# Weight splits moved around three hand-overs: before the samples' maximum, around the attention rows' low part, and beside the last merging

**Profiler page.** One profiled execution on the slowest core, in us unless ns is written; L12 is line 12 of the kernel. 1 busy time (PEld: TensorE's weight loads), 2 busy tenths in 40 slices (PEclk: granted clock), 3 DMA queues, 4 the chain that ended last, 5 costly groups with the idle time before them and its releaser, 6 DMA issues.

```text
span 2796.3 us, 57432 instructions
## 1 busy us (share of the span) xinstructions
PE 2739.5 (98%) x22129; PEld 2637.0 (94%) x22129; DVE 1869.0 (67%) x3592; ACT 1248.8 (45%) x2136; POOL 671.0 (24%) x544
## 2 busy tenths in 40 slices
PE   9999989989999999999999999999999999999999
PEld 9999957878878999999999999999999999999999
DVE  6578546545464667588886444446888888888875
ACT  5444323032334445455455444444444444444463
POOL 4200003000000014000778788760111111111110
PEclk9999969988999999999999999999999999999999
DMA  7555415645776577746777777787666666666643
GB/s 258 184 182 182 156 67 201 240 174 201 280 266 244 180 251 268 274 158 203 205 204 204 204 204 204 203 237 243 227 226 225 226 226 226 227 226 226 227 166 122
DMA packets 168191, 589.23 MB, mean 211 GB/s; under 512 B 53618, under 2 KB 86658, under 8 KB 115474
## 3 DMA queue, kind: packets, MB, share of 16 engines
q1 hardware_dynamic: 104098, 539.96, 54.9%
q0 software_dynamic: 45936, 26.37, 5.3%
q10 hardware_dynamic: 18048, 21.50, 2.2%
HBM read 543.50 MB, written 44.27 MB: 210 GB/s over the span
## 4 chain that ended last, share of the span: by engine, by line
PE 96%; DVE 2%; DMA 1%; ACT 1%; issue 0%; SPq 0%; POOL 0%; DVEq 0%; POOLq 0%; ACTq 0%
PE ps L658 28%; PE ps L659 28%; PE ps L660 28%; PE ps L898 1%; PE ps L738 1%; PE ps L1006 1%; PE ps L722 1%; PE ps L1043 1%; DMA arena<-in_vx 1%; PE ps L883 1%; PE ps L714 1%; PE ps L1051 1%; PE ps L1185 1%; DMA arena<-in_wd 0%; PE ps L1149 0%
## 5 line engine op out<-in xcount | busy, mean ns | idle before, releaser
L463 DVE TENSOR_TENSOR split<-arena,split 128x512 fp32r<-128x512 f32 x1632 | 1196.2, 738 | 724.2 <-ACT split L458 716.0
L458 ACT ACTIVATE split<-arena 128x512 fp32r<-128x512 f32 x1632 | 1026.2, 631 | 1280.8 <-PE ps L660 1273.1
L658 PE MATMUL ps<-split 128*128 128x264 f32 x4224 | 1213.8, 287 | 14.8 <-DVE split L463 13.5
L659 PE MATMUL ps<-split 128*128 128x264 f32 x4224 | 1203.7, 285 | 0.0
L660 PE MATMUL ps<-split 128*128 128x264 f32 x4224 | 1202.7, 285 | 0.0
L658 PEld LDWEIGHTS ps<-split 128*128 128x128 f32 x4224 | 802.5, 190 | 38.2 <-issue 26.8
L659 PEld LDWEIGHTS ps<-split 128*128 128x128 f32 x4224 | 803.1, 190 | 0.6
L660 PEld LDWEIGHTS ps<-split 128*128 128x128 f32 x4224 | 799.0, 189 | 0.0
L658 PE MATMUL ps<-rounded,split 128*128 128x264 f32 x2304 | 655.8, 285 | 5.9 <-DVE split L463 5.9
L659 PE MATMUL ps<-rounded,split 128*128 128x264 f32 x2304 | 655.9, 285 | 0.0
L660 PE MATMUL ps<-rounded,split 128*128 128x264 f32 x2304 | 652.1, 283 | 0.0
(11 more groups left out here) (345 smaller groups left out, 1562.0 us busy)
## 6 DMA issues: line engine op xcount, KB each, us to landing
arena<-in_wd SPq DMA_DIRECT2D x279, 1024.0 KB, 5.0
arena<-in_vd SPq DMA_DIRECT2D x128, 1024.0 KB, 4.8
arena<-in_kx SPq DMA_DIRECT2D x64, 512.0 KB, 4.7
gates<-arena ACTq DMA_DIRECT2D x32, 528.0 KB, 3.2
acts<-arena SPq DMA_DIRECT2D x32, 528.0 KB
arena<-acts SPq DMA_DIRECT2D x32, 528.0 KB, 5.8
arena<-gates SPq DMA_DIRECT2D x32, 528.0 KB, 6.8
arena<-in_vx SPq DMA_DIRECT2D x32, 512.0 KB, 6.7
```

What stands on the lines that cost most here:

```text
L458: nc.scalar.activation(ckh(q), at(WR + (s % 4) * D_MODEL + q * QW, QW), ACT.Copy).then_inc(hi_ready, 1)
L463: nc.vector.tensor_tensor(ckl(q), at(WR + (s % 4) * D_MODEL + q * QW, QW), as_f32(ckh(q)), ALU.subtract).then_inc(lo_ready, 1)
L658: mm(out, wh, xh, start=start, stop=False)
L659: mm(out, wh, xl, start=False, stop=False)
```

**Starting point.**

| what | value |
|---|---|
| time, median of 3 runs | 2800.17 us (2795.47 to 2803.03) |
| the profiled execution's own time | 2797.98 us |
| its span in the profile | 2796.3 us |
| mean granted clock of TensorE | 0.978 of full |
| TensorE matmul busy | 2739.5 us (98%) |
| VectorE busy | 1869.0 us (67%) |
| ScalarE busy | 1248.8 us (45%) |
| GpSimd busy | 671.0 us (24%) |
| TensorE's share of the chain of waits that ended last | 96% |

**Reference program.**

```python
def merge_branches(proj, o_fox, o_gdn, lw):
    ga = jax.nn.sigmoid(proj[..., OFF_GATE:OFF_GATE + D_MODEL])
    gb = jax.nn.sigmoid(proj[..., OFF_GATE + D_MODEL:N_IN])
    m = ga * (o_fox @ lw['w_up_fox']) + gb * (o_gdn @ lw['w_up_gdn'])
    return m @ lw['w_out']
...
# block_sample: o_fox = fox_sample(...) is a softmax over 1024 cached keys and the own one
        pr = jax.nn.softmax(s, axis=-1).astype(va.dtype)
        return jnp.einsum('hqk,khd->qhd', pr, va)
...
    x = x + merge_branches(proj, o_fox, gdn_output(o_g, z, lw), lw)
```

**Patch.** In three places instructions change their place in the lists of ScalarE and VectorE, and one wait on TensorE is cut into sixteen.

- The first gate unit's four high parts stand on ScalarE ahead of the samples' exponentials, and two of its low parts on VectorE ahead of the samples' maximum.
- At the third up unit, ScalarE's rounded copy of the attention rows stands after the first high part of the next unit rather than after all four. VectorE's low part of these rows stands one unit later.
- The first output unit is split during the last up unit. TensorE starts on it without `mt_ready` (all 16 merged blocks) and waits for each merged block as it comes to it.

```diff
-            def split_unit(it, m, s, n, mj=4, h0=None, xs=(...)):
+            def split_unit(it, m, s, n, mj=4, h0=None, parts=h_low, xs=(...)):
...
                         if h0 is not None:
-                            pe.wait_ge(h_low, h0 + k + 1)
+                            pe.wait_ge(parts, h0 + k + 1)
...
-            pe.wait_ge(mt_ready, 1)
-            dense("out", 4, xs=(merged_high, merged_low))
+            for j in range(RING):
+                split_unit(0, 4, S0["out"] + j, JOB["out"] + j, h0=None if j else 0, parts=mg_step, xs=(merged_high, merged_low))
+            dense("out", 4, 1, xs=(merged_high, merged_low))
...
# ScalarE
+            for q in range(RING):
+                high_part(act, 0, 0, S0["gates"], q)
             act.wait_ge(sp_in, 1)
...
-            for q in range(RING):
-                high_part(act, 0, 0, S0["gates"], q)
             act.wait_ge(sq_copied, 1)
...
             for u in range(16):
-                for q in range(RING if u < 15 else 0):
+                for q in range(RING):
                     high_part(act, 0, 0, S0["up"] + u + 1, q)
-                if u == 2:
-                    act.wait_ge(of_ready, 1)
-                    A(sp_(HH, NH * T), at(OT, NH * T), ACT.Copy).then_inc(oh_split, 1)
+                    if u == 2 and q == 0:
+                        act.wait_ge(of_ready, 1)
+                        A(sp_(HH, NH * T), at(OT, NH * T), ACT.Copy).then_inc(oh_split, 1)
...
-            dense_steps(act, S0["out"], 4, high_part, after_out, True, False)
+            dense_steps(act, S0["out"], 4, high_part, after_out, False, False)
...
# VectorE
             V.tensor_copy(sq3, pt3[:, 24:48, SEQ:T]).then_inc(sq_copied, 1)
 
+            for q in range(2):
+                low_part(dve, 0, 0, S0["gates"], q)
             dve.wait_ge(score_ready, 1)
             wait_evac(dve, JOB["sown"])
             ch(V.tensor_reduce(own(1, 2), ps[:, 4:6, :], AX.X, ALU.max))
             ch(V.tensor_reduce(own(3), own(1, 2), AX.X, ALU.max))
             V.tensor_scalar(own(3), own(3), own(0), -1.0, ALU.max, ALU.mult).then_inc(sp_in, 1)
-            for q in range(RING):
+            for q in range(2, RING):
                 low_part(dve, 0, 0, S0["gates"], q)
...
                 dve.sem_inc(evac[n % 4], 1)
+
+            def attention_low():
                 dve.wait_ge(oh_split, 2)
                 V.tensor_tensor(sp_(HL, NH * T), at(OT, NH * T), as_f32(sp_(HH, NH * T)), ALU.subtract).then_inc(ol_split, 1)
                 V.memset(at(ZT, T), 0.0).then_inc(zero_tile, 1)
...
                 if u == 1:
                     attention_out()
+                if u == 2:
+                    attention_low()
             for u in range(8):
-                for q in range(RING if u < 7 else 0):
+                for q in range(RING):
                     low_part(dve, 0, 0, S0["up"] + 9 + u, q)
...
-            dve.wait_ge(mg_step, 16)
-            dve.sem_inc(mt_ready, 1)
...
-            dense_steps(dve, S0["out"], 4, low_part, add_to_x, True, False)
+            dense_steps(dve, S0["out"], 4, low_part, add_to_x, False, False)
```

More of the change, by code:

```diff
@@ L384, in build @@
         dg_ready, sp_in, sp_exp, sp_ready, of_ready = (sem(n) for n in ("dg_ready", "sp_in", "sp_exp", "sp_ready", "of_ready"))
-        mt_ready = sem("mt_ready")
         re_in, re_exp = sem("re_in"), sem("re_exp")
@@ L660, in products, with split_unit @@
                 return mm(out, wl, xh, start=False, stop=stop)
-            def split_unit(it, m, s, n, mj=4, h0=None, xs=(lambda k: hh3[:, k, :], lambda k: hl3[:, k, :])):
+            def split_unit(it, m, s, n, mj=4, h0=None, parts=h_low, xs=(lambda k: hh3[:, k, :], lambda k: hl3[:, k, :])):
                 if n >= JOB["A"] + 7 or not isinstance(it, int):
```

**Forecast.** It took TensorE, busy 98% of the span, as the bound. Terms of 3.9 + 5.9 + 1.6 + 2.9 = 14.3 us, with up to 3 us more from the clock, led to 2785 us, range 2779 to 2791.

**After the run.** Run time went down by 0.72%.

| | before | after |
|---|---|---|
| median of 6 executions each | 2800.65 us | 2778.61 us |
| lowest and highest | 2795.47 to 2803.36 us | 2773.17 to 2788.37 us |
| ratio, 95% interval | 1 | 0.9928 (0.9912 to 0.9944) |
| span of the profiled execution | 2796.3 us | 2774.2 us |
| its mean granted clock | 0.978 | 0.983 |

The change took 22.0 us off the medians, 15.7 to 24.6 us by the interval. Later, beside 17 executions of the kernel before on one chip, the same kernel gained 17.1 us, ratio 0.9941 (0.9928 to 0.9953).

The account below looks back on a forecast made before the run.

Parts of the forecast that it names:

- the work at half speed behind the first two: Behind the 5.88 us wait, some 1.6 us of slow clock should go; behind the gates' wait, up to 3 us, uncounted.
- The three waits: TensorE's waits at gate start, attention rows and output weights: 3.9, 5.9 and 2.9 us to be won.
- The tight hand-over: After the attention rows, the next unit's first low part is ready only about 0.2 us before it is needed.
- strongest doubt: Hand-overs slip, value pages and weights land at old times, new 5 us waits at three places: 2801 us; within 0.3%: 0.16.
- loads moved along: Page loads, released by work before them, were to move forward with what follows the change; no size given.
- The clock after the first wait: At the gates, some 3 us lost at clock 0.50 until about 600; up to 3 us gain, none counted.
- The case between the two that were weighed: At the gates, the remaining 2.7 us idle may or may not bring the clock down; up to 3 us, uncounted.
- The clock after the 2.90 us wait: At the output weights, the clock had not fallen after the wait, so only the 2.9 us wait was counted.

**Why the prediction was right, and where it was not.**

The main cause: at three hand-overs TensorE waited for weight halves that stood on VectorE behind work which TensorE did not want yet, and the change put them ahead of it. In traces of both kernels the three waits fell from 6.57, 5.88 and 2.90 us to 2.69, 0 and 0 us, 12.7 us; the work at half speed behind the first two fell by 1.5 and 1.6 us. That is about 15.8 us. From the end of the delta rule's stage, the last one ahead of the change, to the end of the span, two pairs of traces differ by 16.2 and 17.0 us, and in the later comparison, against 17 executions of the kernel before, the kernel is 17.1 us faster (ratio 0.9941, interval 0.9928 to 0.9953).

- **The three waits.** Forecast: 3.9, 5.9 and 2.9 us. Traces: 3.88, 5.88 and 2.90 us. With one part made alone the kernel took 3.8 us less (the gates' split ahead of the maximum), 7.4 us less (the attention rows' low part later) and 4.6 us less (the output split with single waits), 15.8 us together. The intervals of the first and the third reach to no change. For these two only the traces speak: exactly the one wait shrinks or goes. In the trace with the gates' part alone, what came behind was still no shorter as a whole (2211.6 us against 2209.8), since the clock was at half speed for some 14 us more at other places; the two traces of the whole change have no such surplus.
- **The tight hand-over.** Forecast: after the attention rows the next low part is ready about 0.2 us in time. It was some 0.3 us in time, and no wait came there in any trace with this part.
- **Nothing lands too late.** The forecast's strongest doubt was new waits for value pages and weights. TensorE's waits ahead of the samples' value products add up to 5.4 us after and 6.0 before in the first traces, 5.8 and 4.7 in the second, so no new wait of 5 us came. Not all loads moved along as forecast: the first value pages are issued at the delta rule's end, 4.2 us ahead of TensorE's first gate product before (589.76 against 593.91) and only 0.3 us after (583.86 against 584.14). It did no harm, as the first value product comes some 17 us later.
- **The clock after the first wait: under-sized.** The forecast said that "the remaining idle of about 2.7 us may or may not still bring it down", gave up to 3 us for it and counted none in the sum. It came down all the same, some 0.3 us before TensorE's restart, but it was back after 3.1 us of work rather than 6.0, which saves 1.5 us. The case between the two that were weighed was the one that came.
- **The clock after the 2.90 us wait: a step that failed.** The forecast took one trace's "it had not fallen" for what this wait does. In the kernel with only the attention rows' part changed, the same 2.90 us brought the clock to 1.2 GHz and cost 3.0 us more. In three other traces with that wait it stayed at 2.4 GHz. So the third part is worth 2.9 us in some executions and 5.9 in others, which fits the 4.6 us measured for it, though that interval (0.9973 to 1.0007) is too wide to show it.
- **The size.** The forecast of 2785 us was 14.3 us of gain, rounded up for the clock, on a base of 2800.17; the first comparison gave 2778.61 us, 22.0 us of gain and 0.4 us under the low end of the range. About 1.5 us of the miss is the clock after the first wait. Most of the rest is no part of the change: in the first pair of traces TensorE reached the end of the unchanged stages 5.9 us earlier in the kernel after (580.59 against 586.49). When both kernels were run again, it was 585.32 after and 584.98 before, and kernels with a third of the change had it at 581. The range had no term for such differences between executions of one kernel: the first six of the kernel after lie between 2773 and 2788 us. How much of them arises in those early stages isn't shown, and neither is what sets their clock.
- **Why the output part needed its single waits.** With the split made early and all sixteen merged blocks awaited at once, TensorE waited 4.06 us where it had waited 2.90, and the clock fell in the wait and cost 2.5 us more. By medians 9.7 us of gain were left of 17.1; the two intervals overlap, so it is the trace that shows the loss.

**What to carry to other kernels.**

On an engine that works in order, look at what stands between the bottleneck's last instruction and the operand of its next: anything there whose result is wanted later belongs behind that operand. Moving one producer ahead pushes another back. If the consumer waits for the whole group of that other one, cut its wait into steps as it consumes them, or the move can make things worse, as it did here. Where a stretch of short waits lies ahead of the change, compare the traces from the last common point on, count the time at half speed beside the waits, and take a second trace of both kernels before explaining a difference of some microseconds.

**What the runs showed of the hardware.**

- The granted clock takes different courses through the same instructions. In eight traces the stretch from 345 to 430 us had a mean of 0.68, 0.70 or 0.76, and the end of the stages ahead of the change moved by 6 us, from 580.6 to 586.5. The six executions of the kernel after went from 2773.17 us at a mean clock of 0.983 to 2788.37 us at 0.979. On this the Trainium skill, "TensorE: Matmul & The Clock Gate", section The HAM clock gate, says that the same kernel measures "6, 11, or 14 cold-MMs depending on the HAM phase at kernel start", and that only the two rates occur; the traces here agree, with 0.50 and 1.00 in the short windows and values between only where a window holds a change from one to the other.
- An idle time of the same length may or may not bring the clock down: 2.90 us did in one trace and 2.89 or 2.90 us did not in three; 2.69 us ahead of the gates did in all four traces that have it.
- After such a fall TensorE worked at 1.2 GHz for 3.1, 3.3, 4.9, 5.9 and 6.0 us in different places before the clock rose, so one short wait cost 1.5 to 3.0 us beside itself.
